# A hybrid decoder layer: four sums of squares in the column quarters of the array, and their rows spread by small transfers

## The chip, the cores and the metric

The kernel runs on the 8 NeuronCores of one Trainium2 chip, in two dies of four. Each core computes one batch element and exchanges nothing with the others. A time is the device time of the slowest core in microseconds (us); the median of the runs of the kernel before is 967.96 us. A core has TensorE (PE, matmuls from SBUF into the eight banks of PSUM), VectorE (DVE), ScalarE (ACT), GpSimd (POOL) and SyncE (SP, here only the issuer of transfers). Each works through its own list in order and waits on semaphores.

## The reference

For each of 8 sequences of 4096 positions with 1024 channels:

```python
xn = rms_norm(x, ln_g)
b_gate, c_gate, x_conv, g_conv, x_lru, g_lru = split(xn @ w_in)     # six times 1024 columns
y_conv = b_gate * conv_w3(c_gate * x_conv)
y_conv = headwise_rms_norm(y_conv, 8 heads of 128) * silu(g_conv)
u = conv_w4(x_lru) + bias
r, i = sigmoid(u @ w_a + b_a), sigmoid(u @ w_i + b_i)               # block-diagonal, 64 x 64
a = exp(8 * r * log_sigmoid(lam))
h_t = a_t * h_(t-1) + sqrt(1 - a_t^2) * (i * u)_t
y_lru = headwise_rms_norm(h, 16 heads of 64) * silu(g_lru)
out = rms_norm(x + concat(y_conv, y_lru) @ w_out, final_g)
```

`headwise_rms_norm` divides each head's values at a position by the root of their mean square (plus 1e-6) and multiplies by a learned gain. The matmuls of the kernel are in bf16 with sums in float32.

## The kernel before

Channels lie on the 128 partitions and positions along the free dimension. The sequence is cut in four blocks of 1024 positions, and a block in eight units of 128 channels, so there are NU = 32 units `u`, each with 1024 positions in two halves `i` of 512 (one PSUM bank each). A unit holds one conv head (128 channels) and two LRU heads (64 each). Every engine's program is one loop over `u`; I call one pass a slot, slots 1 to 8 the opening slots, slots 9 to 31 the steady ones.

In a slot PE makes the twelve projections `proj(u, q)` of the unit, eight accumulating matmuls of 512 columns each, in the order of `ORDER1` (opening) or `ORDER` (steady): X and XC are the LRU and conv inputs, GL and GC their gate paths, CC and BB the conv's c and b gates. Projection `q` uses bank `q % 4`, and waits until the engine that reads the bank's last content is done: `tap_x` for X, `copy_xc` for XC, `mul_c` for CC, `silu_l`/`silu_c` for GL/GC, `mul_b` for BB. In steady slots half 0 of XC thus waits for the first `mul_b` of the unit before. The gates R and I of the LRU are four matmuls from `lUH`, the bf16 cast of u (`cast_u`); in steady slots each is a pair of 64 x 64 pieces that lie in different quarters of the array. From slot 9 on PE also makes, for 128 positions of an earlier block, the two output halves of 16 matmuls (`out_half`). Output, gate and norm matmuls share the other four banks in rotation.

The norm of a unit is made one slot later. ACT squares the conv result into `cY2` (`sq_y`) and the scan's h into `lUH` (`sq_h`). PE multiplies the squares with a matrix of ones (`norm_conv`, 128 x 128) and with a block matrix of ones (`norm_lru`), so that each partition of a bank receives the sum of its own head: two matmuls of 512 columns for each. ACT takes Ln of each bank half (`ln_c`, `ln_l`) and Exp of -0.5 times that (`exp_c`, `exp_l`) into `cA` and `l4`, and DVE multiplies with it in `final_c` and `final_l`, which write the bf16 tile `Y` that the output matmuls read.

DVE's part of a slot: `add_out` (adds an output half to the residual row), `gate_c` and `gate_l` (products with the SiLU paths), the taps `tap_u` and `tap_c` of the two convolutions, `cast_u`, `mk_xn` (normalises an input row block), `iu` (i times u, waits for ACT's tanh), `mul_c`, `mul_b`, `drive`, the `scan`, `final_out`, and the two finals. SP issues in a slot: the transpose of a row block of `xn`, the load of the next x rows, a store of a finished output block and the load of a residual block. POOL casts the next unit's weights in by a 1.5 MB transfer when the last BB projection of the unit before is done.

Slot 32 has no projections. PE makes there the output halves of block 23, a first part of block 24 (the 14 products that need no channels of unit 31), and the norms of unit 31. Slot 33 begins with the first parts of 24 and 25 (three times 14 matmuls), and then the late products, which wait for both finals of unit 31.

## Time and profile before

| | |
|---|---|
| median of 3 runs | 967.96 us (967.92 to 968.32) |
| profiled execution, slowest of 8 cores | span 968.1 us (all cores 965.2 to 968.1) |
| granted TensorE clock, mean of a core | 0.997 to 0.999 |
| PE busy | 947.6 us, 98% |
| DVE, ACT, POOL busy | 773.1 (80%), 761.7 (79%), 146.0 (15%) |
| norm matmuls in the trace | 64 of `norm_conv`, 64 of `norm_lru` |
| SP's busiest transfers | x 28 x 512 KB, 4.2 us to land; residual 28 x 512 KB, 13.1 us |

The span is the time from the first to the last instruction. A matmul's duration in the trace (379 ns for 512 columns) is that of its passage; matmuls follow one another faster than that, so the distance between starts is the price of one. A bracket behind a row is the engine's idle time ahead of it and who ended it. A group "x8" gives the start of the first and the length from the first start to the last end.

### The profile page before, as it was taken

How to read it: one execution, taken by the hardware profiler on the slowest of the kernel's cores; microseconds unless marked ns; L12 is line 12 of the kernel's file. 1: busy time of each engine (PE TensorE's matmuls, PEld its weight loads, DVE VectorE, ACT ScalarE, POOL GpSimd, SP SyncE). 2: the span in 40 equal slices, each digit the busy share in tenths (PEclk: the TensorE clock that was granted, in tenths of full speed). 3: DMA queues.
4: the chain of work that ended last, by engine and by line, in shares of the span. 5: the costliest groups of instructions: out<-in, count | busy, mean ns of one | idle time of the engine just before them, and what ended most of it. 6: DMA issues, size and time to landing. Idle time of an engine off the chain costs nothing.

```text
span 968.1 us, 16378 instructions; the slowest of 8 cores (965.2 to 968.1 us)
## 1 busy us (share of the span) xinstructions
PE 947.6 (98%) x4560; PEld 427.4 (44%) x4560; DVE 773.1 (80%) x825; ACT 761.7 (79%) x1053; POOL 146.0 (15%) x274
## 2 busy tenths in 40 slices
...
GB/s 264 157 153 146 126 134 134 132 151 150 94 108 115 109 142 132 100 108 119 111 142 124 102 112 115 115 120 97 72 84 88 109 109 83 73 86 22 110 174 109
DMA packets 47464, 114.48 MB, mean 118 GB/s; under 512 B 28177, under 2 KB 28305, under 8 KB 43538
## 3 DMA queue, kind: packets, MB, share of 16 engines
...
q14 instruction: 45, 0.37, 0.1%
q10 hardware_dynamic: 432, 0.37, 0.1%
...
## 4 chain that ended last, share of the span: by engine, by line
PE 95%; DMA 1%; ACT 1%; issue 1%; DVE 0%; SPq 0%; POOL 0%; ACTq 0%; DVEq 0%; POOLq 0%
PE ps L447 67%; PE ps L539 23%; PE ps L508 1%; PE ps L503 1%; DMA Y<-x 1%; PE ps L494 1%; PE ps L497 1%; ACT junk L652 0%; SPq L249 0%; PE ps L460 0%; POOL sti L344 0%; DVE cB L943 0%; ACT l L736 0%; ACT sti L658 0%; DVE cB L949 0%
## 5 line engine op out<-in xcount | busy, mean ns | idle before, releaser
L447 PE MATMUL ps<-xnT,wbuf 128*128 128x512 bf16 x3056 | 677.9, 379 | 0.9 <-ACT l L683 0.5
L447 PEld LDWEIGHTS ps<-xnT,wbuf 128*128 128x128 bf16 x3056 | 296.9, 98 | 365.8 <-issue 12.7
L539 PE MATMUL ps<-wout,Y 128*128 128x512 bf16 x1024 | 229.0, 379 | 0.0
L539 PEld LDWEIGHTS ps<-wout,Y 128*128 128x128 bf16 x1024 | 100.2, 98 | 120.8
L908 DVE SCALAR_TENSOR_TENSOR l<-l,PAR,l 128x1024 f32<-128x1024 f32 x96 | 123.0, 1281 | 10.2 <-ACT l L683 3.7
L1040 DVE TENSOR_TENSOR xr<-ps,xr 128x512 f32<-128x512 f32 x56 | 38.5, 690 | 89.0 <-PE ps L539 89.0
L764 ACT ACTIVATE l<-ps,epsb 128x512 f32<-128x512 f32 x64 | 42.1, 696 | 73.0 <-PE ps L508 73.0
L349 POOL TENSOR_TENSOR sto<-sto,mhalf 128x1 f32<-128x1 f32 x31 | 30.5, 985 | 375.3 <-DVE sto L1012 375.3
L943 DVE SCALAR_TENSOR_TENSOR cB<-cA,PAR,cB 128x1024 f32<-128x1024 f32 x64 | 82.1, 1282 | 6.3 <-POOL cA L371 3.0
L994 DVE TENSOR_TENSOR_SCAN l<-l,HS 128x1024 f32<-128x1024 f32 x32 | 75.2, 2351 | 7.2 <-DVE l L986 7.2
L754 ACT ACTIVATE cA<-ps,epsb 128x512 f32<-128x512 f32 x64 | 40.5, 687 | 31.5 <-PE ps L503 31.5
L703 ACT ACTIVATE cSG<-ps 128x512 f32<-128x512 f32 x64 | 38.2, 596 | 28.5 <-PE ps L447 28.3
L980 DVE SCALAR_TENSOR_TENSOR l<-l,l 128x1024 f32<-128x1024 f32 x32 | 39.1, 1223 | 24.3 <-ACT l L718 24.3
L652 ACT ACTIVATE junk<-xin 128x1024 bf16<-128x1024 f32 x28 | 30.6, 1094 | 22.9 <-DVE xin L1040 22.9
L710 ACT ACTIVATE l<-ps,PAR 128x512 f32<-128x512 f32 x64 | 45.1, 706 | 2.0 <-PE ps L497 2.0
L683 ACT ACTIVATE l<-ps,PAR 128x512 f32<-128x512 f32 x64 | 46.3, 776 | 0.0
L344 POOL TENSOR_TENSOR sti<-sti,mhalf 128x1 f32<-128x1 f32 x24 | 28.7, 1198 | 115.1 <-DVE sti L1006 115.1
L986 DVE TENSOR_TENSOR l<-l 128x1024 f32<-128x1024 f32 x32 | 39.1, 1221 | 6.1 <-ACT l L730 5.0
L949 DVE TENSOR_TENSOR cB<-ps,cB 128x512 f32<-128x512 f32 x64 | 41.2, 685 | 3.2
L697 ACT ACT_TABLE_LOAD x32 | 41.1, 1283 | 3.4 <-PE ps L447 2.9
L929 DVE TENSOR_TENSOR cA<-ps,cB 128x512 f32<-128x512 f32 x64 | 41.7, 682 | 1.0 <-PE ps L447 0.9
L967 DVE SCALAR_TENSOR_TENSOR Y<-cSG,PAR,cA 128x1024 bf16<-128x1024 f32 x32 | 41.0, 1282 | 0.7
...
## 6 DMA issues: line engine op xcount, KB each, us to landing
...
xin<-x SPq DMA_DIRECT2D x28, 512.0 KB, 4.2
xr<-x SPq DMA_DIRECT2D x28, 512.0 KB, 13.1
out<-xr SPq DMA_DIRECT2D x27, 512.0 KB, 3.0
Y<-x SPq DMA_DIRECT2D x8, 512.0 KB, 11.6
wout<-w_out_r POOLq DMA_DIRECT2D x8, 512.0 KB, 15.0
l<-w_in_r SPq DMA_DIRECT2D x4, 512.0 KB, 14.0
out<-xin SPq DMA_DIRECT2D x4, 512.0 KB, 2.7
```

Source lines behind the costliest of these rows:

```text
L447: last = h.matmul(b, lhsT=wbuf[s][:, kk, k, :], rhs=xnT[m % 2][:, k, half(i)], start=(k == 0), stop=(k == NK - 1))
L539: last = h.matmul(bank[b], lhsT=y_block(m, t, c), rhs=wout[:, c, half(i)], start=(c == 0), stop=(c == 15))
L683: h.activation(out=l2[u % 2][:, half(i)], in_=pbank(u, "X", i), func=AF.Identity, scale=PW(j, P_LW + 3), bias=PW(j, P_LB)).then_inc(a_U, 1)
L697: h.activation(out=l5[u % 2][:, half(i)], in_=pbank(u, "GL", i), func=AF.Silu).then_inc(a_SL, 1)
L710: h.activation(out=l3[:, half(i)], in_=bank[abank("R", n)], func=AF.Tanh, scale=0.5, bias=PW(u % 8, P_BAH)).then_inc(a_TR, 1)
L764: h.activation(out=l4[:, half(i)], in_=bank[abank("NL", n)], func=AF.Ln, scale=1.0 / 64, bias=epsb[:]).then_inc(a_LL, 1)
L908: h.scalar_tensor_tensor(out=b[:], in0=l1[:, 3 - k:TS + 3 - k], scalar=PW(j, P_LW + 3 - k), in1=b[:], op0=ALU.mult, op1=ALU.add).then_inc( ...
L929: h.tensor_tensor(out=cA[:, 2 + i * H:2 + (i + 1) * H], in0=pbank(u, "CC", i), in1=cB[:, half(i)], op=ALU.mult).then_inc(v_CX, 1)
L943: h.scalar_tensor_tensor(out=cB[:], in0=cA[:, 2 - k:TS + 2 - k], scalar=PW(j, P_CW + 2 - k), in1=cB[:], op0=ALU.mult, op1=ALU.add).then_in ...
L949: h.tensor_tensor(out=cB[:, half(i)], in0=pbank(u, "BB", i), in1=cB[:, half(i)], op=ALU.mult).then_inc(v_Y, 1)
L967: h.scalar_tensor_tensor(out=y_of(m, 0, j), in0=tiles8(cSG[u % 2][:]), scalar=PW(j, P_CG), in1=tiles8(cA[:, 0:TS]), op0=ALU.mult, op1=ALU. ...
L994: h.tensor_tensor_scan(out=l2[u % 2][:], data0=l3[:], data1=l4[:], initial=HS[:, j:j + 1], op0=ALU.mult, op1=ALU.add).then_inc(v_H, 1)
```

## The change

The two norm matrices `ones` and `blk` become one tile `nrm` of 2 x 32 columns: the first 32 columns are ones, of the second 32 the first 16 sum the upper 64 partitions and the last 16 the lower 64, times 2 (so that one scale of 1/128 serves both norms). `norms` issues four matmuls with 32 weight columns into the four partition quarters of one bank: conv half 0, conv half 1, LRU half 0, LRU half 1. One Ln and one Exp of 128 x 512 on ACT (`rstd_norms`) turn the bank into the tile `R4`. The rows of `R4` are copies of one another within a quarter (within 16 rows for the LRU heads). SP then spreads them to full tiles by transfers inside SBUF (`spread_norms`): 8 of 32 rows x 2 KB into `RC` for the conv norm, and, when `gate_l`, `save_h` and `sq_h` have released the scan's tile, 16 of 16 rows x 2 KB into `l2`. The finals wait for these transfers (`d_RC`, `d_RL`).

With it go: one group instead of two on PE, behind projection 4 in opening slots, behind projection 3 in the others; `final_c` behind `iu` (opening) or `final_out` (steady), `final_l` behind the last `tap_c`; a single `xn` buffer (with `lUH` as the second for the first eight blocks); `cY2` also takes the unused squares of `square_row`, in place of `junk`.

```diff
-    def norm_conv(h, u, i):
-        b = aux_free(h, "NC", 2 * u + i)
+    def norms(h, u):
+
+        b = aux_free(h, "N", u)
         h.wait_ge(a_Y2, u + 1)
-        h.matmul(bank[b], lhsT=ones[:], rhs=cY2[:, half(i)], start=True, stop=True).then_inc(e_NC, 1)
-
-    def norm_lru(h, u, i):
-        b = aux_free(h, "NL", 2 * u + i)
         h.wait_ge(a_H2, u + 1)
-        h.matmul(bank[b], lhsT=blk[:], rhs=lUH[:, half(i)], start=True, stop=True).then_inc(e_NL, 1)
+        last = None
+        for j in range(4):
+            last = h.matmul(bank[b][j * 32:(j + 1) * 32, :], lhsT=nrm[:, j // 2, :],
+                            rhs=(cY2, lUH)[j // 2][:, half(j % 2)], start=True, stop=True)
+        last.then_inc(e_N, 1)
...
+    def spread_norms(h, u):
+
+        if not 0 <= u < NU:
+            return
+        l2u = l2[u % 2]
+        h.wait_ge(a_RN, u + 1)
+        if u >= 1:
+            h.wait_ge(v_NC, u)
+        for q in range(4):
+            for i in range(2):
+                h.dma_start(out=RC[q * 32:(q + 1) * 32, half(i)], in_=R4[i * 32:(i + 1) * 32, :]).then_inc(d_RC, 16)
+        h.wait_ge(v_HM, u + 1)
+        h.wait_ge(p_HS, u + 1)
+        h.wait_ge(a_H2, u + 1)
+        for q in range(8):
+            for i in range(2):
+                r = 64 + 32 * i + 16 * (q // 4)
+                h.dma_start(out=l2u[q * 16:(q + 1) * 16, half(i)], in_=R4[r:r + 16, :]).then_inc(d_RL, 16)
+
...
         for u in range(NU + 9):
+            spread_norms(h, u - 1)
             transpose_x(h, u + 8)
             load_x(h, u + 10)
...
-    def ln_c(h, u, i):
...
-    def exp_l(h, u):
-        h.wait_ge(a_LL, 2 * u + 2)
-        h.activation(out=l4[:], in_=l4[:], func=AF.Exp, scale=-0.5).then_inc(a_RL, 1)
+    def rstd_norms(h, u):
+
+        h.wait_ge(e_N, u + 1)
+        if u >= 1:
+            h.wait_ge(d_RC, 128 * u)
+            h.wait_ge(d_RL, 256 * u)
+        h.activation(out=R4[:], in_=bank[abank("N", u)], func=AF.Ln, scale=1.0 / 128, bias=epsb[:]).then_inc(a_LN, 1)
+        h.wait_ge(a_LN, u + 1)
+        h.activation(out=R4[:], in_=R4[:], func=AF.Exp, scale=-0.5).then_inc(a_RN, 1)
...
     def final_c(h, u):
         m, j = divmod(u, 8)
-        h.wait_ge(a_RC, u + 1)
+        h.wait_ge(d_RC, 128 * (u + 1))
...
     def final_l(h, u):
         m, j = divmod(u, 8)
-        h.wait_ge(a_RL, u + 1)
+        h.wait_ge(d_RL, 256 * (u + 1))
```

On PE, in a steady slot, from behind the gates of one unit to the next gates; before (`ones` and `blk` are the norm matrices, `wout` the output weights):

```order
L447 MATMUL ps<-xnT1,wbuf1 128x512 x40
L447 MATMUL ps<-xnT1,wbuf0 128x512 x24
L539 MATMUL ps<-wout,Y 128x512 x16
L503 MATMUL ps<-cY2,ones 128x512 x2
L447 MATMUL ps<-xnT1,wbuf0 128x512 x8
L539 MATMUL ps<-wout,Y 128x512 x16
L508 MATMUL ps<-lUH,blk 128x512 x2
L447 MATMUL ps<-xnT1,wbuf0 128x512 x24
```

and now (`nrm` is the shared norm matrix):

```order
L474 MATMUL ps<-xnT1,wbuf1 128x512 x40
L474 MATMUL ps<-xnT1,wbuf0 128x512 x24
L567 MATMUL ps<-wout,Y 128x512 x16
L474 MATMUL ps<-xnT1,wbuf0 128x512 x8
L534 MATMUL ps<-cY2,nrm 32x512 x2
L534 MATMUL ps<-lUH,nrm 32x512 x2
L567 MATMUL ps<-wout,Y 128x512 x16
L474 MATMUL ps<-xnT1,wbuf0 128x512 x24
```

The two norm groups have become one, between the third-bank projection and the second output half.

On DVE, in a steady slot, from the last cast to `mul_b` (L949 before, L948 now); before, with the semaphores that each waits for:

```order
L967 SCALAR_TENSOR_TENSOR Y<-cSG0,PAR,cA 128x1024 [waits a_RC,v_YM,e_O]
L975 SCALAR_TENSOR_TENSOR Y<-l5_0,PAR,l4 128x1024 [waits a_RL,v_HM,e_O]
L1012 TENSOR_SCALAR sto0<-sto0 128x1 [waits a_SQ]
L980 SCALAR_TENSOR_TENSOR l4<-l4,l2_1 128x1024 [waits a_TI]
L929 TENSOR_TENSOR cA<-ps,cB 128x512 [waits e_CC,a_XC,v_NC,p_HC]
L929 TENSOR_TENSOR cA<-ps,cB 128x512 [waits e_CC,a_XC]
L937 TENSOR_SCALAR cB<-cA,PAR 128x1024 [waits v_CX]
L1048 SCALAR_TENSOR_TENSOR xr0<-xr0,sto0,fgb 128x1024 [waits p_PO]
L943 SCALAR_TENSOR_TENSOR cB<-cA,PAR,cB 128x1024 [waits p_HA,v_CV]
L943 SCALAR_TENSOR_TENSOR cB<-cA,PAR,cB 128x1024 [waits v_CV]
L949 TENSOR_TENSOR cB<-ps,cB 128x512 [waits e_BB,v_CV] x2
L986 TENSOR_TENSOR l4<-l4,l1 128x1024 [waits a_M,v_IU]
```

and now:

```order
L1011 TENSOR_SCALAR sto0<-sto0 128x1 [waits a_SQ]
L979 SCALAR_TENSOR_TENSOR l4<-l4,l2_1 128x1024 [waits a_TI]
L928 TENSOR_TENSOR cA<-ps,cB 128x512 [waits e_CC,a_XC,p_HC]
L928 TENSOR_TENSOR cA<-ps,cB 128x512 [waits e_CC,a_XC]
L936 TENSOR_SCALAR cB<-cA,PAR 128x1024 [waits v_CX]
L1047 SCALAR_TENSOR_TENSOR xr0<-xr0,sto0,fgb 128x1024 [waits p_PO]
L966 SCALAR_TENSOR_TENSOR Y<-cSG0,PAR,RC 128x1024 [waits d_RC,v_YM,e_O]
L942 SCALAR_TENSOR_TENSOR cB<-cA,PAR,cB 128x1024 [waits p_HA,v_CV]
L942 SCALAR_TENSOR_TENSOR cB<-cA,PAR,cB 128x1024 [waits v_CV]
L974 SCALAR_TENSOR_TENSOR Y<-l5_0,PAR,l2_0 128x1024 [waits d_RL,v_HM,e_O]
L948 TENSOR_TENSOR cB<-ps,cB 128x512 [waits e_BB,v_CV] x2
```

The finals (the rows that write `Y`) stood right behind the cast; they now stand on either side of the two last taps of the conv, ahead of `mul_b`.

On DVE, in an opening slot, from the last tap of u to the conv taps; before (L929 and L928 are `mul_c`, L1001 and L1000 `gate_l`):

```order
L967 SCALAR_TENSOR_TENSOR Y<-cSG0,PAR,cA 128x8x128 [waits a_RC,v_YM]
L916 CAST lUH<-l2_1 128x1024 [waits v_U,e_NL]
L929 TENSOR_TENSOR cA<-ps,cB 128x512 [waits e_CC,a_XC,v_NC,p_HC]
L1001 TENSOR_TENSOR l5_0<-l2_0,l5_0 128x1024 [waits v_H,a_SL]
L1006 TENSOR_SCALAR sti4<-sti4 128x1 [waits a_SQ]
L1027 SCALAR_TENSOR_TENSOR xn1<-xin1,sti3,lng 128x1024 [waits p_PI,d_T1]
L975 SCALAR_TENSOR_TENSOR Y<-l5_0,PAR,l4 128x8x128 [waits a_RL,v_HM]
L929 TENSOR_TENSOR cA<-ps,cB 128x512 [waits e_CC,a_XC]
L937 TENSOR_SCALAR cB<-cA,PAR 128x1024 [waits v_CX]
L943 SCALAR_TENSOR_TENSOR cB<-cA,PAR,cB 128x1024 [waits p_HA,v_CV]
L980 SCALAR_TENSOR_TENSOR l4<-l4,l2_1 128x1024 [waits a_TI]
```

and now:

```order
L1000 TENSOR_TENSOR l5_0<-l2_0,l5_0 128x1024 [waits v_H,a_SL]
L916 CAST lUH<-l2_1 128x1024 [waits v_U,e_N]
L928 TENSOR_TENSOR cA<-ps,cB 128x512 [waits e_CC,a_XC,p_HC]
L1005 TENSOR_SCALAR sti4<-sti4 128x1 [waits a_SQ]
L1026 SCALAR_TENSOR_TENSOR xn<-xin1,sti3,lng 128x1024 [waits p_PI,d_T0]
L928 TENSOR_TENSOR cA<-ps,cB 128x512 [waits e_CC,a_XC]
L936 TENSOR_SCALAR cB<-cA,PAR 128x1024 [waits v_CX]
L942 SCALAR_TENSOR_TENSOR cB<-cA,PAR,cB 128x1024 [waits p_HA,v_CV]
L979 SCALAR_TENSOR_TENSOR l4<-l4,l2_1 128x1024 [waits a_TI]
L966 SCALAR_TENSOR_TENSOR Y<-cSG0,PAR,RC 128x8x128 [waits d_RC,v_YM]
L942 SCALAR_TENSOR_TENSOR cB<-cA,PAR,cB 128x1024 [waits v_CV]
L974 SCALAR_TENSOR_TENSOR Y<-l5_0,PAR,l2_0 128x8x128 [waits d_RL,v_HM]
```

`gate_l` took `final_c`'s place ahead of the cast, and nothing but the statistics and `mk_xn` now stands between the two `mul_c`; both finals stand behind `iu`.

On SP, the issues of one steady slot now (before, the first four rows were not there):

```order
L302 DMA RC<-R4 32x512 [waits a_RN,v_NC]
L302 DMA RC<-R4 32x512 x7
L309 DMA l2_1<-R4 16x512 [waits v_HM,p_HS,a_H2]
L309 DMA l2_1<-R4 16x512 x15
L269 DMA_TRANSPOSE xnT0<-xn 128x8x128 [waits v_XN,d_T1]
L257 DMA xin0<-x 128x1024 [waits v_XN]
L290 DMA out<-xr1 128x1024 [waits v_F]
L283 DMA xr1<-x 128x1024 [waits d_o1]
```

## Rows read from the trace of the kernel before

**Rows 1.** The page, busy us of each engine, its share, its instructions.

```profile
PE 947.6 (98%) x4560; PEld 427.4 (44%) x4560; DVE 773.1 (80%) x825; ACT 761.7 (79%) x1053; POOL 146.0 (15%) x274
```

**Rows 2.** Timeline of TensorE, steady slot of unit 18: start, us, engine, line, operation, names, count.

```profile
394.96 13.99 PE L447 MATMUL ps<-xnT,wbuf 128*128 128x512 bf16 x64
408.79 3.62 PE L539 MATMUL ps<-wout,Y 128*128 128x512 bf16 x16
...
418.29 5.34 PE L447 MATMUL ps<-xnT,wbuf 128*128 128x512 bf16 x24
423.56 0.40 PE L494 MATMUL ps<-lUH,gw 64*64 64x512 bf16 x2
...
423.80 0.38 PE L494 MATMUL ps<-lUH,gw 64*64 64x512 bf16 x2
...
424.12 3.20 PE L447 MATMUL ps<-xnT,wbuf 128*128 128x512 bf16 x14
```

**Rows 3.** Timeline of VectorE in the same slot; brackets: idle before, and what ended it.

```profile
397.64 1.23 DVE L980 SCALAR_TENSOR_TENSOR l<-l,l 128x1024 f32<-128x1024 f32 x1 [0.64 <-ACT l L718]
...
402.34 2.67 DVE L943 SCALAR_TENSOR_TENSOR cB<-cA,PAR,cB 128x1024 f32<-128x1024 f32 x2 [0.21 <-POOL cA L371]
405.11 1.29 DVE L949 TENSOR_TENSOR cB<-ps,cB 128x512 f32<-128x512 f32 x2
...
422.42 1.28 DVE L967 SCALAR_TENSOR_TENSOR Y<-cSG,PAR,cA 128x1024 bf16<-128x1024 f32 x1
423.62 1.28 DVE L975 SCALAR_TENSOR_TENSOR Y<-l,PAR,l 128x1024 bf16<-128x1024 f32 x1
```

**Rows 4.** Timeline of ScalarE in the same slot: the gates' tanh.

```profile
424.35 0.69 ACT L710 ACTIVATE l<-ps,PAR 128x512 f32<-128x512 f32 x1
...
425.40 1.28 ACT L718 ACTIVATE l<-ps,PAR 128x512 f32<-128x512 f32 x2
```

**Rows 5.** Timeline of TensorE in the opening slots of units 7 and 8.

```profile
198.48 0.81 PE L497 MATMUL ps<-lUH,gw 128*128 128x512 bf16 x3
199.13 1.89 PE L447 MATMUL ps<-xnT,wbuf 128*128 128x512 bf16 x8
...
220.93 0.81 PE L497 MATMUL ps<-lUH,gw 128*128 128x512 bf16 x3
```

**Rows 6.** Timeline of VectorE in the opening slot of unit 7.

```profile
201.53 0.68 DVE L929 TENSOR_TENSOR cA<-ps,cB 128x512 f32<-128x512 f32 x1
...
208.86 1.23 DVE L986 TENSOR_TENSOR l<-l 128x1024 f32<-128x1024 f32 x1 [0.69 <-ACT l L730]
...
219.18 0.68 DVE L916 CAST lUH<-l 128x1024 bf16<-128x1024 f32 x1
```

**Rows 7.** Timeline of SyncE at the start; then DMA issues: KB each, median us to landing.

```profile
1.46 0.37 SPq L249 DMA_DIRECT2D Y<-x  x1
1.88 0.42 SPq L286 DMA_DIRECT2D l<-w_in_r  x1
...
xr<-x SPq DMA_DIRECT2D x28, 512.0 KB, 13.1
...
out<-xin SPq DMA_DIRECT2D x1, 256.0 KB, 2.1
...
idb<-ident_bf ACTq DMA_DIRECT2D x1, 32.0 KB, 2.4
```

**Rows 8.** Timelines of TensorE, VectorE and ScalarE in slot 32.

```profile
905.67 0.59 PE L503 MATMUL ps<-cY,ones 128*128 128x512 bf16 x2
...
909.99 52.40 PE L539 MATMUL ps<-wout,Y 128*128 128x512 bf16 x242
...
903.28 2.35 DVE L994 TENSOR_TENSOR_SCAN l<-l,HS 128x1024 f32<-128x1024 f32 x1 [0.24 <-DVE l L986]
...
905.78 1.06 ACT L747 ACTIVATE lUH<-l 128x1024 bf16<-128x1024 f32 x1 [2.06 <-DVE l L994]
```

**Rows 9.** The page's groups of instructions: the Ln of 512 columns.

```profile
L754 ACT ACTIVATE cA<-ps,epsb 128x512 f32<-128x512 f32 x64 | 40.5, 687 | 31.5 <-PE ps L503 31.5
```

More of the change, by code:

```diff
@@ L74, in build_program @@
     xr = [sb("xr%d" % i, [128, D], F32) for i in range(2)]
-    xn = [sb("xn%d" % i, [128, D], BF16) for i in range(2)]
-    junk = sb("junk", [128, D], BF16)
+    xn = sb("xn", [128, D], BF16)
     st_i = [sb("sti%d" % i, [128, 4], F32) for i in range(8)]
@@ L144, in build_program @@
     d_ox = [sem("d_ox%d" % i) for i in range(2)]
+    d_RC, d_RL = (sem("d_" + k) for k in ("RC", "RL"))
     NINI = 7
@@ L240, in build_program, with xn_of @@
     tiles8 = lambda ap: ap.rearrange("p (a t) -> p a t", t=128)
+    def xn_of(g):
+        return lUH if g < 8 and g % 2 else xn
     def load_x(h, g):
@@ L298, in sp_program @@
             load_w(h, kind)
-        h.dma_start(out=ones[:], in_=ones_d).then_inc(d_nrm, 16)
-        h.dma_start(out=blk[:], in_=blk_d).then_inc(d_nrm, 16)
+        h.dma_start(out=nrm[:].rearrange("p a c -> p (a c)"), in_=nrm_d).then_inc(d_nrm, 16)
         load_x(h, 8)
@@ L514, in transposes @@
         for k in range(NK):
-            last = h.transpose(out=bank_bf[b][:, k * 128:(k + 1) * 128], in_=xn[g % 2][:, k * 128:(k + 1) * 128],
+            last = h.transpose(out=bank_bf[b][:, k * 128:(k + 1) * 128], in_=xn_of(g)[:, k * 128:(k + 1) * 128],
                                identity=idb[:])
@@ L639, in square_row @@
             h.wait_ge(a_SQ, n)
+        if way == "out":
+            h.wait_ge(e_N, min(g + 9, NU))
+        elif g >= 10:
+            h.wait_ge(e_N, g - 9)
         if way == "in":
@@ L776, in end_act @@
         h.wait_ge(a_SQ, len(squares))
[L777 removed]
+        h.activation(out=cY2[:, half(0)], in_=last_x[:, half(0)], func=AF.Square, accum_out=st[:, 0:1]).then_inc(a_last, 1)
         h.wait_ge(a_last, 1)
```

127 lines of the change are left out of this document (47 added, 80 removed).

## The prediction

> **What bounds the kernel now.** I read the page's busy shares and its chain first: TensorE (PE) is busy 98% of the span, DVE (VectorE) 80%, ACT (ScalarE) 79% [rows 1], and the chain is PE nearly throughout. Busy share alone says little for a pipelined engine, so I went to the timeline of PE in one slot and looked for gaps: from the first matmul behind the gates of a unit (394.96) to the next such one (424.12) there are 29.16 us and no idle bracket [rows 2]. In the opening slots (units 1 to 8, no output matmuls) gates start at 198.48 and 220.93: 22.45 us for 104 matmuls, a pitch of 0.216 us, again no gap [rows 5]. So today each us taken off PE is a us of the kernel, as long as the others keep up. Whether they do is the question, so the rest is read from the loops between engines: DVE must free PSUM banks and cast for the gates, ACT squares and takes Ln and Exp.
>
> **Array time.** Before, the four norm matmuls of a unit cost 4 x 0.216 = 0.86 us. After, four 32-column matmuls stand in one bank's four quarters. No row shows that shape; the nearest are the gates, 64x64 pieces of the array. The 24 matmuls ahead of them start at 418.29, so a plain successor would start at 418.29 + 24 x 0.216 = 423.47; the gates start at 423.56 (0.09 to change over), their second group of four 0.24 later, and the next plain matmul 0.32 after that [rows 2]. A single group should cost 0.09 + 0.32 = 0.41. Bounds: 0.22 if nothing is lost at a change; 4 x 0.216 + 0.2 = 1.06 if quarters that all stream 128 rows do not overlap. I take 0.41: 0.45 less per unit, 14.4 us over 32 units if PE remained the bound everywhere.
>
> The Trainium skill (TensorE: Matmul & The Clock Gate, Part 3) has four packed tiles last one matmul plus about 4 ns each; TensorEngine Tiling (Array Packing), Key Properties, says that changing the tiling mode drains the array. The gates' 0.09 and extra 0.10 at their two ends agree with the second. By the first alone the group would add about 0.23, and the forecast below would be some 4 us lower (0.18 in 22 slots).
>
> **Steady slots (10 to 31).** ACT loses four Ln and two Exp and gains one of each at 512 columns; it is not late here any more. DVE does the same work, but both final products move from before `iu` to behind `final_out` and `tap_c(2)`, that is in front of `mul_b`, which frees the bank of XC half 0 of the next unit. Before, they ran in time in which DVE would have waited for ACT's tanh; there they cost nothing. Now, with the gates' start (423.56, less the slot of 29.16: 394.40) as zero:
> - XC half 0 of the next unit starts 8 matmuls ahead of 408.79, at 407.06, so at 12.66 [rows 2]; nothing between changes.
> - `iu` starts today at 397.64, 3.24 [rows 3], because ACT was behind. With ACT free, tanh R starts when the gate is out, 0.40 + 0.13 = 0.53, and 2.45 later `iu` can start (today 424.35 to 426.80, which is 397.64 a slot on [rows 3, 4]): 2.98, 0.26 earlier.
> - `iu` to the start of the first `mul_b` is 405.11 - 397.64 = 7.47 [rows 3]. Two finals of 1.20 (422.42 to 423.62 [rows 3]) come on top; the halo wait of 0.21 and 0.08 in front of `tap_c(1)`, and the 0.18 between dependent operations in front of `mul_b`, are covered by them: +1.93. `mul_b` ends at 2.98 + 7.47 + 1.93 + 0.68 = 13.06, PE sees it about 0.15 later (ACT starts at 905.78 on a scan that ends at 903.28 + 2.35 = 905.63 [rows 8]): 13.21.
>
> PE then stands 13.21 - 12.66 = 0.55 us at that bank. It had gained 0.45. Net +0.10 a slot, 22 slots: **+2.2**. Bounds: -0.45 (no stall) to +0.4 a slot (another 0.3 of handoffs). In slot 9 DVE comes from the opening order and is in time: **-0.45**.
>
> The transfers do not decide here: the reciprocal roots are ready some 7 us ahead of the next gates, RL's 16 transfers (the LRU rows into `l2`) wait for `gate_l` about 2 us ahead of them, and `final_l` comes 11 us behind the gates.
>
> **Opening slots (2 to 8).** Here DVE is nearly full and the order does more. `gate_l` and `final_l` no longer stand before the second `mul_c`, so DVE arrives there before PE has made it: CC half 1 ends at 199.13 + 1.89 = 201.02, 2.54 behind the gates at 198.48 [rows 5], plus 0.17 for the handoff = 2.71 (DVE is there at about 1.7 and idles 1 us; before it started at 201.53, 3.05, unhindered [rows 6]). From there the loop back to the next gates is DVE's alone: to `drive` 208.86 - 201.53 less its wait of 0.69 = 6.64 [rows 6]; + 2.40 for the finals - 0.18; `drive` to cast 219.18 - 208.86 = 10.32; `gate_l` instead of `final_c` ahead of the cast - 0.06; cast 0.68; handoff 0.14. Sum 22.65, against 22.45 today, while PE alone would need 22.00. The 0.69 goes since ACT is earlier, and is paid again as the wait for CC. +0.20 x 7 slots = **+1.4**. Bounds: -0.45 a slot (PE bound) and, with a late transfer, the first rival.
>
> **Transfers.** SyncE (SP) issues 8 + 16 transfers a unit, one after another, ahead of the transpose and the load of x. Plain issues behind one another start 0.42 apart (1.46 to 1.88 [rows 7]). The nearest landing of a 32 KB transfer is 2.4 us [rows 7]; bounds are the 2.1 of a larger store on an idle queue and, beside a weight load, the 13.1 of the residual rows [rows 7]. In an opening slot norms start 5.5 ahead of the gates, their result (0.40), a handoff (0.15), Ln of 0.69 [rows 9] and an Exp of the same size, 1.35 for both, end at -3.6, so the last of 24 issues starts at -3.5 + 23 x 0.42 = 6.2 and lands at 8.6. `final_l` stands at 2.71 + (6.64 - 1.29 to the first `mul_b`) + 1.02 = 9.08: half a us to spare. I cost it at nothing. The transpose and the x load start about 4 us later than now; the buffers are asked for a slot later.
>
> The Trainium skill (DMA: Bandwidth & Descriptors, Rules for kernel authors) speaks against such transfers: coalesce, under 64 KB one pays mostly overhead. These have 64 and 32 KB. The 2.4 us for 32 KB agree; its fixed cost of about 2.0 us (stated for the other issue path) would take 0.3 off the tail below.
>
> **The tail.** This is the largest term. In slot 32 PE has only output matmuls. The conv norm at 905.67 did not need the LRU's squares; the LRU norm came 3.9 us later. Now one group needs both. Squares end today at 905.78 + 1.06 = 906.84 [rows 8]; the scan before them moves with `mul_b`, here by 2.40 - 0.18 - 0.26 = 1.96 (today's slot has no halo wait), so PE may start at 906.84 + 1.96 + 0.15 = 908.95: 3.2 us idle behind 905.67 + 0.09. Then: results 0.40, handoff 0.15, Ln and Exp 1.35: 910.85. RC's 8 issues end at 914.3. The output half behind the group runs from 909.27 for 3.62 [rows 2], and then `add_out` (0.7, as `mul_b`) and `gate_l` (1.2) end at 914.9, so the 16 RL issues begin at 914.9, the last at 914.9 + 15 x 0.42 = 921.2, landing 923.6; `final_l` 1.28, handoff 0.15: the late part of the output products starts at 925.1. Today it starts 42 matmuls behind 909.99 [rows 8], at 919.05. PE has 58 matmuls to cover 909.27 to 921.8 and then stands 3.3. **+6.0**, bounds 4.5 (0.34 an issue, 2.1 landing) and 9.
>
> **Sum.** -0.45 + 2.2 + 1.4 + 6.0 = +9.15. The profiled span is 968.1, which would make 977.25; the median of the runs is 967.96, a tenth lower: **977.1 us**. The start (slots 0 and 1) keeps its pace: slot 1's gates already wait for the cast.
>
> **Rivals.**
> - *Late rows in the opening slots.* RL's last transfer lands after DVE's `final_l`. For it: only 0.5 us of slack, 24 issues each paying any slip, and DMA engines busy with weights until about 1.5 us behind the gates. Against: RL's issues come mostly behind that. At 0.49 an issue and 3.1 to land the wait is 7.8 + 3.1 - 9.08 = 1.8 us, in 7 slots 12.7, and 1.5 more in the tail: 991. Chance 0.17.
> - *Quarters run one after another.* 1.06 a group: +0.65 in each steady slot, hidden in the opening ones by DVE's loop: 977.1 + 23 x 0.65 = 992. Against: the gates overlap four at a time; for: their operands stand in half the rows. The change would then not do what it says. Chance 0.07.
> - *PE stays the bound (faster).* If `mul_b` is ready by 12.66 in the steady slots, PE keeps its 0.45. It decides at 0.55 us in a DVE chain of ten operations: ACT's tanh starting earlier, or a final that fills a wait that I count as work. Then 22 x -0.45 instead of +2.2, opening slots perhaps also at 22.2: 977.1 - 12.1 - 3 = 962. For it: DVE as a whole idles 20% of the span. Against: most of that idle time lies behind `scan`, where it waits for output matmuls, and not in the stretch from `iu` to `mul_b`. Chance 0.14.
> - The forecast: 0.62, its own range 971 to 985.
>
> **Numbers.** A difference under 0.2% (1.9 us) can't be told from none. Faster than 966.0: 0.14 of the third rival less a little, 0.13. Within 966.0 to 969.9: its edge and the lowest part of the forecast, 0.09. Slower: 0.78. Range 966 to 989: it leaves out most of the faster case and of the two slow ones.
>
> **What would show it.** On the timeline of PE: a 32-column group every slot with about 0.41 to the next plain matmul (0.22 or 1.06 refute it); an idle bracket of about 0.5 released by DVE `mul_b` in front of XC half 0 in each steady slot; two gaps of about 3 us near 908 to 925, released by ACT's square and DVE's `final_l`. On DVE: an idle of 1 us released by PE before the second `mul_c` in opening slots, gates 22.65 apart; steady gates 29.25 apart. `final_c` and `final_l` should show no idle released by a transfer, save in slot 32; SP's issues 0.42 apart. Wrong if gates come 28.7 apart in the steady slots, or 24 in the opening ones.

## The result, and the profile after

The changed kernel takes **1207.8 us** (median of 4 runs, 1199.0 to 1221.7), the kernel before beside it 967.9 us (967.8 to 968.3): a ratio of **1.244** (95% interval 1.238 to 1.251). Forecast were 977.1 us, range 966 to 989. The sign was right, the size wrong by 231 us. Now and then the cores of one die get a lower clock and a run takes longer than its fellows; ratios leave such runs out, and where a time below is of one run, its second was such a run.

The profiled execution has a span of 1201.1 us, 233.0 more than that of before. Its page, where [rows 1] had PE at 98%: the first row is the busy time of each engine, the next two are PE's busy share and granted clock in 40 slices (tenths), then the chain of waits by engine and by line.

```profile
PE 969.3 (81%) x4471; PEld 424.1 (35%) x4560; DVE 770.8 (64%) x825; ACT 681.1 (57%) x925; POOL 151.7 (13%) x274
...
PE   5957755685469969797889696996979999999978
...
PEclk9978877887789989899989798998989999999989
...
SPq 31%; PE 29%; DMA 22%; issue 8%; ACT 6%; DVE 3%; DVEq 0%; ACTq 0%; POOL 0%; POOLq 0%
SPq L309 20%; PE ps L474 17%; PE ps L567 11%; DMA l<-R 11%; SPq L302 10%; DMA out<-xr 7%; DMA xnT<-xn 3%; DVE cB L948 1%; DMA Y<-x 1%; ACT R L777 1%; ACT R L779 1%; DVE cSG L954 1%; ACT L747 1%; SPq L269 1%; ACT l L747 1%
```

DVE does what it did and ACT does less. The chain is no longer PE's: SP's two lines that issue the rows' transfers (L302 for RC, L309 for RL into `l2`) hold 30% of it, their landings another 11%. The list of waits of the kernel after (engine, line, what ended the wait: us in total, times, longest us) and SP's own list, its last two lines, say who stands and for what:

```profile
ACT cY L764 <- DVE cB L948: 199.5, 31, 16.3
DVE Y L974 <- DMA l<-R: 177.2, 18, 15.8
PE ps L474 <- DVE cB L948: 163.7, 27, 15.6
...
SPq L297 <- ACT R L779: 272.2, 25, 16.6
SPq L276 <- DMA out<-xr: 160.6, 26, 13.7
```

`final_l` (L974) waits for RL's rows, 18 times and up to 15.8 us; `mul_b` (L948) stands behind it, and PE, which wants the bank that `mul_b` frees, and ACT, which squares its result, stand behind that. SP's own waits are for the exponential (L779), its normal wait for work, and for stores to land ahead of the next residual load (L276): 160.6 us, where the kernel before has 72.0.

The first full opening slot, timelines of SP, DVE and PE (start, us, engine, line, operation, names, count, and in brackets the idle time before it):

```profile
58.54 5.27 SPq L302 DMA_DIRECT2D RC<-R  x8
64.03 10.98 SPq L309 DMA_DIRECT2D l<-R  x16
75.17 5.55 SPq L269 DMA_TRANSPOSE xnT<-xn  x1
...
70.15 1.28 DVE L966 SCALAR_TENSOR_TENSOR Y<-cSG,PAR,RC 128x1024 bf16<-128x1024 f32 x1 [1.19 <-DMA RC<-R]
85.86 1.29 DVE L974 SCALAR_TENSOR_TENSOR Y<-l,PAR 128x1024 bf16<-128x1024 f32 x1 [13.23 <-DMA l<-R]
...
62.14 0.84 PE L524 MATMUL ps<-lUH,gw 128*128 128x512 bf16 x3
...
87.89 8.12 PE L474 MATMUL ps<-xnT,wbuf 128*128 128x512 bf16 x24 [14.34 <-DVE cB L948]
95.94 0.39 PE L534 MATMUL ps<-cY,nrm 128*32 128x512 bf16 x2
...
96.27 5.35 PE L474 MATMUL ps<-xnT,wbuf 128*128 128x512 bf16 x23
...
101.47 0.81 PE L524 MATMUL ps<-lUH,gw 128*128 128x512 bf16 x3
```

Three things to read. The 16 issues take 10.98 us, so they start **0.69 apart** on average. The last starts near 64.03 + 15 x 0.69 = 74.4 and DVE is released at 85.86: it took **some 11.4 us to land**. And PE, after idling 14.34 us, makes 24 matmuls in 8.12 us, which took 5.34 in [rows 2]: its granted clock from 87.9 to 96 is 0.65 of the full one, so for part of that stretch it was granted 1.2 and not 2.4 GHz. Gates come at 62.14 and 101.47, 39.33 apart, where [rows 5] had 22.45.

What makes the landing late is seen on POOL. Its weight load is issued in the middle of SP's sixteen, and in such a slot the last `l<-R` is in some 2 us behind that load. The first line below is POOL's in this slot, the other two are all landings of the two transfers (us min/median/max, `l<-R` first, then `wbuf`):

```profile
70.65 0.58 POOL L361 DMA_DIRECT2D wbuf<-w_in_r  x1 [4.17 <-PE ps L474]
...
DMA to landing us min/median/max: 1.9/2.0/12.6
...
DMA to landing us min/median/max: 10.5/12.2/15.1
```

Half of the row transfers land in 2.0 us; those that are under way with a weight load take up to 12.6.

By distance of the gates (first matmul of one unit's to the next's), before to after: units 2 to 9, 184.9 to 315.2 us (**+130.3**); the 16 slots to unit 25, 466.4 to 556.5 (**+90.1**); the last six, 29.15 to 29.36 a slot (+1.2); the end behind the last gates, 78.1 to 91.1 (**+13.0**). The start gives back 1.6. Of the 16 slots, eight take 37 to 42 and eight 29.3 to 30.0, mostly in turn. Two neighbours, SP's sixteen, then DVE and POOL:

```profile
515.95 10.97 SPq L309 DMA_DIRECT2D l<-R  x16
...
546.53 10.87 SPq L309 DMA_DIRECT2D l<-R  x16
...
528.57 1.29 DVE L974 SCALAR_TENSOR_TENSOR Y<-l,PAR 128x1024 bf16<-128x1024 f32 x1 [0.68 <-DMA l<-R]
...
563.74 1.29 DVE L974 SCALAR_TENSOR_TENSOR Y<-l,PAR 128x1024 bf16<-128x1024 f32 x1 [5.81 <-DMA l<-R]
...
526.54 0.57 POOL L361 DMA_DIRECT2D wbuf<-w_in_r  x1 [1.19 <-PE ps L474]
556.58 0.57 POOL L361 DMA_DIRECT2D wbuf<-w_in_r  x1 [1.19 <-PE ps L474]
```

In the first, the weight load is issued 0.4 us before the last row transfer has been (526.92), and the rows come just in time. In the second SP itself began late, at 541.34, behind a store that had to land before `load_r` (L276); the weight load was issued 0.8 us before the end of the sixteen, and `final_l` stood 5.81 us.

Five of the last six slots load weights too, and their rows are in time. SP has no transpose and no load of x to issue there any more; it begins its sixteen 1.0 to 1.4 us ahead of the gates (1021.80 in this slot), and they are out before the weight load is issued:

```profile
1020.42 10.00 SPq L309 DMA_DIRECT2D l<-R  x16
...
1031.71 0.58 POOL L361 DMA_DIRECT2D wbuf<-w_in_r  x1 [3.58 <-PE ps L474]
```

So a weight load does not by itself hold the rows up; it does so where it starts among the sixteen issues.

### The profile page after: what moved, and what is told of

The parts are those of the page before. It is cut to its first block, busy times and chain, and to the rows that moved or that the text cites. A ratio compares the mean times of both kernels' runs of the same rounds, so it can differ in the third digit from the quotient of the medians.

```text
span 1201.1 us, 16823 instructions; the slowest of 8 cores (1176.3 to 1201.1 us)
## 1 busy us (share of the span) xinstructions
PE 969.3 (81%) x4471; PEld 424.1 (35%) x4560; DVE 770.8 (64%) x825; ACT 681.1 (57%) x925; POOL 151.7 (13%) x274
## 4 chain that ended last, share of the span: by engine, by line
SPq 31%; PE 29%; DMA 22%; issue 8%; ACT 6%; DVE 3%; DVEq 0%; ACTq 0%; POOL 0%; POOLq 0%
SPq L309 20%; PE ps L474 17%; PE ps L567 11%; DMA l<-R 11%; SPq L302 10%; DMA out<-xr 7%; DMA xnT<-xn 3%; DVE cB L948 1%; DMA Y<-x 1%; ACT R L777 1%; ACT R L779 1%; DVE cSG L954 1%; ACT L747 1%; SPq L269 1%; ACT l L747 1%
## 5 line engine op out<-in xcount | busy, mean ns | idle before, releaser
L474 PE MATMUL ps<-xnT,wbuf 128*128 128x512 bf16 x2985 | 706.0, 392 | 201.9 <-DVE cB L948 163.7
L474 PEld LDWEIGHTS ps<-xnT,wbuf 128*128 128x128 bf16 x3056 | 300.9, 100 | 587.4 <-issue 258.1
L567 PE MATMUL ps<-wout,Y 128*128 128x512 bf16 x1006 | 234.6, 388 | 8.9 <-DVE Y L974 7.7
L974 DVE SCALAR_TENSOR_TENSOR Y<-l,PAR 128x1024 bf16<-128x1024 f32 x32 | 41.0, 1283 | 177.3 <-DMA l<-R 177.2
L567 PEld LDWEIGHTS ps<-wout,Y 128*128 128x128 bf16 x1024 | 100.3, 100 | 135.5 <-issue 26.3
L764 ACT ACTIVATE cY<-cB 128x1024 bf16<-128x1024 f32 x32 | 33.8, 1056 | 199.5 <-DVE cB L948 199.5
L724 ACT ACTIVATE cSG<-ps 128x512 f32<-128x512 f32 x64 | 38.2, 596 | 74.4 <-PE ps L474 74.4
L712 ACT ACTIVATE cB<-ps 128x512 f32<-128x512 f32 x64 | 38.2, 604 | 71.2 <-DVE cSG L954 68.6
L376 POOL TENSOR_TENSOR sto<-sto,mhalf 128x1 f32<-128x1 f32 x31 | 30.5, 984 | 328.6 <-DVE sto L1011 328.6
L409 POOL COPY HS<-l 128x1 f32<-128x1 f32 x32 | 12.3, 383 | 393.0 <-DVE l L993 393.0
L928 DVE TENSOR_TENSOR cA<-ps,cB 128x512 f32<-128x512 f32 x64 | 41.9, 684 | 20.4 <-PE ps L474 20.4
L675 ACT ACTIVATE cY<-xin 128x1024 bf16<-128x1024 f32 x28 | 29.8, 1064 | 32.3 <-DVE xin L1039 32.3
L675 ACT ACTIVATE cY<-xr 128x1024 bf16<-128x1024 f32 x27 | 28.5, 1057 | 32.3 <-DVE xr L1039 32.3
L696 ACT ACTIVATE l<-ps 128x512 f32<-128x512 f32 x64 | 35.1, 594 | 17.6 <-PE ps L474 16.4
## 6 DMA issues: line engine op xcount, KB each, us to landing
xin<-x SPq DMA_DIRECT2D x28, 512.0 KB, 10.2
```

Source lines behind the costliest of these rows:

```text
L474: last = h.matmul(b, lhsT=wbuf[s][:, kk, k, :], rhs=xnT[m % 2][:, k, half(i)], start=(k == 0), stop=(k == NK - 1))
L567: last = h.matmul(bank[b], lhsT=y_block(m, t, c), rhs=wout[:, c, half(i)], start=(c == 0), stop=(c == 15))
L675: h.activation(out=cY2[:], in_=buf, func=AF.Square, accum_out=acc[:, 0:1]).then_inc(a_SQ, 1)
L928: h.tensor_tensor(out=cA[:, 2 + i * H:2 + (i + 1) * H], in0=pbank(u, "CC", i), in1=cB[:, half(i)], op=ALU.mult).then_inc(v_CX, 1)
L974: h.scalar_tensor_tensor(out=y_of(m, 1, j), in0=tiles8(l5[u % 2][:]), scalar=PW(j, P_LG), in1=tiles8(l2[u % 2][:]), op0=ALU.mult, op1=ALU. ...
```

## Experiments

All ratios are to the kernel before, run in the same session on the same chip.

### The quarters without the transfers

```diff
-            spread_norms(h, u - 1)
-        h.wait_ge(d_RC, 128 * (u + 1))     # final_c
+        h.wait_ge(a_RN, u + 1)
-        h.wait_ge(d_RL, 256 * (u + 1))     # final_l
+        h.wait_ge(a_RN, u + 1)
```

> The changed kernel without its 24 transfers a unit: RC is filled with ones once and final_l multiplies with the scan's own tile, so the rows of the norms are left out of the output; everything else stays, the finals' places on VectorE too. Theory A (the whole excess over my forecast is the transfers: 0.69 us an issue where I took 0.42, and their landing beside the weight load): the terms of the forecast that have nothing to do with transfers remain, 968 - 0.45 + 2.2 + 1.4 + 2.7 in slot 32 = 974, gates 29.25 apart in steady slots and 22.65 in opening ones. Rival B (the new order on VectorE, the single xn buffer or the column tiles cost much by themselves): over 1000.

**976.5 us** (975.9 to 977.9), ratio 1.008 (1.006 to 1.010). Gates 22.6 apart in the opening slots and 29.3 in steady ones. Everything in the forecast's sum but the transfers is in this kernel, and it loses 0.8%, some 7 us. PE's timeline, a steady slot's bank and the end:

```profile
407.83 1.89 PE L474 MATMUL ps<-xnT,wbuf 128*128 128x512 bf16 x8 [0.39 <-DVE cB L947]
...
911.36 0.61 PE L534 MATMUL ps<-cY,nrm 128*32 128x512 bf16 x2 [2.89 <-ACT lUH L769]
```

### The finals back in their old places

On top of the last one, `final_c` and `final_l` stand where the kernel before has them:

```diff
+                final_c(h, u - 1)
                 cast_u(h, u)
...
-                final_c(h, u - 1)
                 tap_c(h, u, 2)
-                final_l(h, u - 1)
```

> As the kernel without transfers, and both finals at the places on VectorE that they had before (so it has the shared norm group, the one Ln and Exp, and nothing else of the price). It shows what the column quarters save by themselves. Theory A: 0.45 us a unit where TensorE is the bound again, gates 28.7 and 22.0 apart, and a gap of 1.3 us in slot 32: 968 - 13.5 + 1 = about 956. Rival (the quarters' drain or the lost slack eats it): 966 to 970.

**957.0 us** (956.2 to 957.3), ratio 0.987 (0.985 to 0.989); gates 22.0 and 28.7 apart. So the quarters do save 0.43 a slot (29.15 - 28.72 and 22.45 - 22.02), even in the opening. Moving the finals behind `iu` and the taps takes back 0.55 to 0.6 a slot and 3.3 us in the end, 19.5 in all. The finals had been moved because their rows come later.

### No weight load from unit 2 on

```diff
-                cast_w(h, u + 2)
```

> The changed kernel with all 24 transfers a unit, without the reload of the input weights from unit 2 on (units 0 and 1's weights are used again, so the projections are not the reference's). It takes away the 1.5 MB that the transfers meet on the DMA engines. Theory A1 (issue time alone): the last of RL's issues still starts 16.5 us behind the roots, so opening slots stay 5 to 7 us over 22.6; landing 2 us after: opening slots about 29, steady ones 29.5 to 31, in all 1020 to 1050. Theory A2 (issue time is harmless, the landing behind the weight load is all): 975 to 985. If neither the issues nor the weights matter: 1200.

**1041.4 us**, ratio 1.075 (1.072 to 1.077). Opening slots 28.0 to 30.0, steady ones 29.3, now and then 29.7 to 30.8. SP's issues are nearly as slow as before (15 in 9.67 us, 0.64 each), but their landings (6.2 us at most, 12.6 before) and DVE's waits shrink:

```profile
134.53 1.29 DVE L975 SCALAR_TENSOR_TENSOR Y<-l,PAR 128x1024 bf16<-128x1024 f32 x1 [4.43 <-DMA l<-R]
...
DVE Y L975 <- DMA l<-R: 47.2, 11, 8.9
```

This is within the 1020 to 1050 of theory A1. Beside the 976.5 without transfers: the transfers by themselves cost 65 us, 52 of them in the gates of units 2 to 9, and meeting the weight loads costs the other 166. The 166 holds more than the landing of the rows: SP's waits for stores (160.6 us in the change) are 104.1 here, and the mean granted clock of the slowest core is 0.973 and not 0.910.

### A quarter of the bytes

The same 24 transfers carry 128 columns and not 512 each:

```diff
-h.dma_start(out=l2u[q * 16:(q + 1) * 16, half(i)], in_=R4[r:r + 16, :])
+h.dma_start(out=l2u[q * 16:(q + 1) * 16, i * H:i * H + 128], in_=R4[r:r + 16, 0:128])
```

> The changed kernel with the same 24 issues a unit, each of 128 columns (512 B rows) instead of 512, so three quarters of each root row are not spread. Theory A (the number of issues and the packets' turns behind the weight load decide, not the bytes): issues still start 0.69 apart, time within 3% of the changed kernel, 1170 to 1210. Rival (bytes or port time decide): under 1050, and issues nearer to 0.4 apart.

**1220.5 us**, ratio 1.259 (1.252 to 1.267), a little above the 1170 to 1210 expected and no better than the change itself. The sixteen issues still take as long, and the rows land as late (up to 12.1 us):

```profile
63.12 11.80 SPq L309 DMA_DIRECT2D l<-R  x16
```

So the bytes are not what costs. The partitions that a transfer touches are the same here; that it is the number of transfers, and not of partitions, is seen in the kernel by DRAM below, where one load that fills all 128 partitions of RC holds SP 0.39 us and the eight copies held it 5.

### RC's transfers on ScalarE's queue

```diff
         h.activation(out=R4[:], in_=R4[:], func=AF.Exp, scale=-0.5).then_inc(a_RN, 1)
+        for q in range(4):
+            for i in range(2):
+                h.dma_start(out=RC[...], in_=R4[...]).then_inc(d_RC, 16)
```

> After, with RC's eight transfers a unit issued from ScalarE's queue, right behind the exponential, RL's sixteen from SP as they are. If the 0.69 us from issue to issue is what one queue's sequencer takes, ScalarE is held some 5 us a slot ahead of its next square, and SP's sixteen start 5 us sooner: final_l's wait shrinks by up to 5 us a slot and ScalarE's chain to the gates grows by 5; sum 1150 to 1230 us. If the pitch is a limit of something that all queues share, SP's sixteen slow down beside ScalarE's eight and nothing is gained: 1205 to 1260.

**1067.5 us** (1065.9 to 1069.1), ratio 1.102 (1.099 to 1.104): 140 us under the change, far below the range that I had given it. ACT's and SP's timelines in one steady slot, and what is left of DVE's wait:

```profile
529.66 6.73 ACTq L780 DMA_DIRECT2D RC<-R  x8
536.54 1.28 ACT L713 ACT_TABLE_LOAD   x1 [7.00 <-issue]
...
534.42 9.79 SPq L304 DMA_DIRECT2D l<-R  x16
...
DVE Y L975 <- DMA l<-R: 5.9, 2, 5.6
```

SP and POOL in an opening slot (gates at 198.15):

```profile
196.72 10.11 SPq L304 DMA_DIRECT2D l<-R  x16
...
209.15 0.58 POOL L356 DMA_DIRECT2D wbuf<-w_in_r  x1 [4.87 <-PE ps L469]
```

The two queues issue side by side, so the pitch belongs to a queue: SP's is 0.61 here, and ACT's, 0.84 in this slot while both issue, has a median of 0.63 over the run, as SP's has in the change. `final_l`'s wait falls from 177.2 to 5.9 us. In its place ACT is held, 7.0 us in this slot: steady slots are now 30.5 to 33.4 apart, opening ones 25.5 to 26.3 but for one of 32.3. In the opening slot shown the sixteen start 1.4 us ahead of the gates, where the change has them 1.9 behind, and are out 8.7 us behind them, and the weight load is issued only after that. The Trainium skill (DMA: Bandwidth & Descriptors, Rules for kernel authors) says that spreading transfers over issuing engines brings no bandwidth and "only saves sequencer issue time". This run agrees on issue time, and it was what was short here: the second queue is worth 140 us; the landings' median stays 2.0 us for `l<-R`. It does not measure bandwidth.

### The issues alone, in the kernel before

```diff
+                h.wait_ge(a_RC, u)
...
+                for q in range(4):
+                    for i in range(2):
+                        h.dma_start(out=RD[...], in_=lng[...]).then_inc(d_S, 16)
...
+                h.wait_ge(d_S, 384 * (u - 1) + 128)
+                for q in range(8):
...
```

> The kernel before, with 24 SBUF to SBUF transfers a unit added on SP's queue at the places where the kernel after has them, 896 B a partition into a tile that nobody reads; no engine waits for them. Theory A (the loss comes by the wait of the finals for late rows): the queue is held 16.6 us a slot, transposes and loads have room left in most slots; 968 to 990 us. Theory B (the loss comes by what stands behind the 24 issues on SP: transposes, loads of x, stores, whose lateness reaches PE): 1020 us or more, with PE waiting for xnT.

**1111.0 us** (one run; seven cores' spans 1042 to 1057, one 1110). Theory B, and more than I had thought: 24 transfers for which no computing engine waits cost 75 to 143 us. The waits are other ones than in the change: the loads and transposes of x that stand behind the issues on SP.

```profile
SPq L315 <- DMA RD<-lng: 118.0, 32, 15.6
...
ACT junk L668 <- DMA xin<-x: 85.3, 12, 17.7
PE ps L463 <- DMA xnT<-xn: 48.9, 3, 23.8
```

But the experiment holds more than issues. Its edit lets SP itself wait in each slot until the first eight of its transfers have landed (L315: 118.0 us in all, up to 15.6), which the change does not do. So it shows that lateness on SP's queue reaches PE and ACT by the loads of x; what the issues alone would cost the kernel before is not shown. In the change, where the waits for rows stretch the slots, PE waits for xnT 3 times, 32.4 us, next to the 163.7 behind `mul_b`.

### The rows by DRAM, four transfers

```diff
+        h.dma_start(out=rows_d[8 * (u % 2):8 * (u % 2) + 8, :], in_=R4[0:128:16, :]).then_inc(d_RS, 16)
...
+        h.dma_start(out=RC[:].rearrange("p (a t) -> p a t", t=512),
+                    in_=bass.AP(rows_d.tensor, row, [[0, 128], [2 * 512, 2], [1, 512]])).then_inc(d_RC, 16)
+        for q in range(2):
+            h.dma_start(out=RL[q * 64:(q + 1) * 64, :]..., in_=...).then_inc(d_RL, 16)
```

> After, but the rows go round by four transfers a unit in place of 24: eight rows of R4 (now bf16) are stored to a scratch in DRAM by one transfer, and three loads read them back with a partition step of zero, one into RC and two into a bf16 tile RL of its own, so that neither waits for gate_l or the squares of h. The finals stand where DVE idled: behind the scan in steady slots (2.54 us idle there in the run with the finals back and no transfers), between the second mul_b and drive in the opening slots. Theory A (the 24 issues at 0.69 us are the loss, on the queue and in the waits behind it): four issues of 0.7 us, SP free for the other transfers, two landings of 2 to 6 us that end before the finals; gates 22.0 to 22.6 apart in the opening, 28.7 to 28.9 in steady slots, 956 to 966 us. Theory B (any transfer on the way from the exponential to the finals comes behind the weight load's packets): two landings in a chain make it worse, rows 15 to 25 us late in the opening, gates over 28 there, over 1050 us.

**990.2 us** (989.5 to 991.2), ratio 1.022 (1.020 to 1.024): 218 us of the 240 are back, but it is not the 956 to 966 expected. The steady slots are as hoped, 28.7 apart with the finals behind the scan, save two of 31.7 and 29.3. The opening's are not: 22.8 to 27.2, 17.8 us over the kernel before together. The end costs 8.0 more; there PE stands 5.34 us for the `final_l` of unit 30, which comes behind the scan of unit 31. SP and DVE in an opening slot:

```profile
134.97 0.60 SPq L317 DMA_DIRECT2D rows<-R  x1
140.34 1.28 SPq L271 DMA_TRANSPOSE xnT<-xn  x1
...
142.73 0.39 SPq L303 DMA_DIRECT2D RC<-rows  x1
143.16 1.27 SPq L306 DMA_DIRECT2D RL<-rows  x2
...
148.66 1.28 DVE L976 SCALAR_TENSOR_TENSOR Y<-cSG,PAR,RC 128x1024 bf16<-128x1024 f32 x1 [0.78 <-DMA RC<-rows]
150.46 1.28 DVE L984 SCALAR_TENSOR_TENSOR Y<-l,PAR,RL 128x1024 bf16<-128x1024 f32 x1 [0.51 <-DMA RL<-rows]
```

A load of the rows takes 3.3 to 8.8 us to land (median 5.8), and the finals in front of `drive` push the scan late. Part of the lateness is SP's order: the loads of the rows stand behind the transpose, which waits for `xn`, so in this slot they are issued 7.8 us behind the store. Whether the opening slots have room for the round trip with the loads ahead of the transpose was not tried.

### The same with final_c behind iu

```diff
                 iu(h, u)
+                final_c(h, u - 1)
                 tap_c(h, u, 2)
                 mul_b(h, u, 0)
                 mul_b(h, u, 1)
-                final_c(h, u - 1)
                 final_l(h, u - 1)
```

> As the kernel with the rows by DRAM, but in the opening slots final_c stands behind iu and final_l between the second mul_b and drive: drive then has 1.28 us ahead of it in place of 2.56, and mul_b comes 1.28 us later. Theory A: within 4 us of its sibling, 956 to 966 us, whichever of scan (ScalarE's squares of h) or mul_b (the bank of PE) is the tighter. Theory B: final_c waits for rows 4 us earlier than its sibling's, so it loses more, over 1060 us.

**1007.7 us**, ratio 1.040 (1.038 to 1.042). The opening slots are 25.2 to 29.7 apart, 2.1 more each than its sibling's, steady ones the same 28.7. It is neither "within 4 us" nor over 1060: `final_c` meets its rows earlier and the slots grow, as theory B says, but by 2 us each and not by ten.

### The rows last in SP's order

```diff
-            spread_norms(h, u - 1)
             transpose_x(h, u + 8)
             load_x(h, u + 10)
+            spread_norms(h, u - 1)
```

> After, with each slot's transpose of xn and load of x issued on SP's queue ahead of the 24 transfers of the rows, not behind them. Theory A (most of the loss is the finals' wait for the rows): the rows come 5 to 8 us later still, since the transpose waits for xn behind the second mul_c's neighbours, so 1230 us or more. Theory B (most of the loss is what stands behind the 24 issues on SP's queue and reaches PE as late columns of x): the 32 us for which PE waited for xnT go, and the time falls to 1100 to 1170 us.

**1377 us** (one run). The wait for xnT is gone from PE's list, and the kernel is some 170 us slower still: gates 39 to 44 apart in the opening, 43 to 45 in the steady slots that have a transpose. The finals' waits, and SP's for `xn`:

```profile
DVE Y L974 <- DMA l<-R: 243.4, 24, 15.2
...
DVE Y L966 <- DMA RC<-R: 91.5, 23, 16.7
...
SPq L264 <- DVE xn L1026: 509.1, 24, 32.1
```

SP stands for `xn` with the rows' transfers behind it, so they go out behind the gates in every such slot. In the change, then, the rows' own lateness decides, and what stands behind them on the queue is second. The size of the loss here is that of the new wait for `xn` and no measure of the old one.

### Shared only where there is room

Units 0 to 7 and the last of each block of eight are normalized as in the kernel before; the other 21 share the array, their rows by DRAM, their finals behind the scan.

```diff
+    new = lambda u: 8 <= u < NU and u % 8 != 7
...
+            if late:
+                final_c(h, u - 1)
+                final_l(h, u - 1)
```

> A version meant to beat both kernels. Units 0 to 7 (whose finals stand in the opening slots, bound by VectorE) and the last unit of each block of eight are normalized as in the kernel before: four matmuls, no transfer. The other units from 8 on share the array by quarters, and their rows go by DRAM (one store, three loads), with the finals behind the scan, where VectorE waits for TensorE anyway. Theory A (in the run with all units by DRAM the steady slots were 28.7 apart and the opening lost 27 us to rows and to drive behind the finals): opening slots 22.0 to 22.6, steady slots 28.7 where the unit shares and 29.15 where it does not, the end as in the kernel before; 21 shared units by 0.45 us save 9: 956 to 962 us. Theory B (the transfers cost the steady slots something that the gates' distance does not show, such as a late load in the end): 966 or more.

**968.5 us**, ratio 0.9986 (0.9974 to 0.9998). The last gates stand at 881.1, 8.9 us ahead of the kernel before, and the end gives 8.2 of it back. PE in slot 32:

```profile
899.25 5.88 PE L606 MATMUL ps<-wout,Y 128*128 128x512 bf16 x14 [5.34 <-DVE Y L1061]
```

The output product that fills this slot needs the blocks up to unit 30, and unit 30's `final_l` now stood behind the scan of unit 31. One more unit as before:

```diff
-    new = lambda u: 8 <= u < NU and u % 8 != 7
+    new = lambda u: 8 <= u < NU - 2 and u % 8 != 7
```

> The mixed kernel, with unit 30 normalized as in the kernel before too, so that 20 units share and not 21. In the mixed kernel's slot 32 TensorE waited 5.3 us for final_l of unit 30, which stood behind the scan of unit 31 (PE L606, 899.25, idle 5.34 before it). Theory A: that wait, and the 7.6 us by which the squares of unit 31 came late behind it, was what ate the 9 us by which its last gate came earlier than in the kernel before; gone, 962 to 964 us, 0.5% under the kernel before. Theory B: the gain is eaten elsewhere in the end (the last outs, stores): 966 to 969 us, no change.

**961.0 us** (960.8 to 961.4, 5 runs), ratio **0.992** (0.990 to 0.993): a full kernel that beats both, the kernel before by 0.8%. PE's wait is gone (the end is 78.1 us long, as before), and in the steady slots DVE does both finals where it idled for the output product:

```profile
494.53 1.26 DVE L1053 SCALAR_TENSOR_TENSOR Y<-cSG,PAR,RC 128x1024 bf16<-128x1024 f32 x1
495.71 1.28 DVE L1061 SCALAR_TENSOR_TENSOR Y<-l,PAR,RL 128x1024 bf16<-128x1024 f32 x1
497.15 0.69 DVE L1126 TENSOR_TENSOR xr<-ps,xr 128x512 f32<-128x512 f32 x1 [0.17 <-PE ps L606]
```

## Why the prediction was wrong

- **Array time: right.** The group stands at 95.94 and the next plain matmul at 96.27; with the 0.09 ahead of it 0.42, forecast 0.41. The run with the finals back keeps 0.43 in every slot.
- **Steady slots: engines right within 0.2, transfers missed.** PE idles 0.39 at XC half 0, released by `mul_b` (forecast 0.55); gates 29.3 apart without transfers, forecast 29.25. In the change the last six slots and eight of the 16 before them show it; the other eight were hit by the transfers. "The transfers do not decide here" was wrong, by 90 us: it set the rows' issues against `final_l` without their pitch and without the weight load, which is issued some 10 us behind the gates.
- **Opening slots: right without the transfers.** 22.6 apart (22.65), DVE idle 1.03 us before the second `mul_c`, released by PE (1 us). With them the slots took 39, and the sign that I had named for "wrong", 24, was passed by far.
- **The tail: first half right, second missed.** The wait for the squares was 2.89 (3.2). `final_l` held PE 7.74 us and not 3.3, since RC's eight and RL's sixteen issues took 4.95 and 9.99 us, 0.62 each and not 0.42. Most of the rest is the clock, which the forecast had at full: behind that idle PE was granted 0.72 of it from 1149 to 1160. The tail cost 13.0, forecast 6.0, bounds 4.5 to 9.
- **Transfers: this step failed.** I costed them at nothing, with half a us of slack in an opening slot. Two terms were wrong. The *issue pitch*: 0.42, read from two loads at the start [rows 7], was 0.62 to 0.69 for 16 to 32 partitions of SBUF to SBUF. Over 23 steps that is 6 us; the run without weight loads shows what it comes to: opening slots of 28 to 30 us, and 65 us in all. The *landing*: 2.4 us was right for those that fly alone (median 2.0). I had named 13.1 beside a weight load as the bound, and then set it aside with "RL's issues come mostly behind that"; at the real pitch they meet the next weight load, issued 8.5 us behind the gates (70.65 - 62.14), and the last takes 11.4. The sum for the slot above: last issue 12.3 and not 6.2 behind the gates, landing 23.7 and not 8.6; less the 0.5 of slack, 14.6 against 13.23 + 1.19 = 14.4 of idle on DVE. At the forecast pitch the last issue, 6.2 behind the gates, would have been ahead of that load, so by this arithmetic the pitch is the error that let the late landing in; the run with RC's transfers on ScalarE's queue, where the sixteen are out before the load and land in time, bears it out.
- **After-effects that I had not priced.** PE, left idle, was granted 0.81 of the full clock from 60 to 280 us and 0.91 up to 900 (1.00 before), which is how 22.6 + 14.4 = 37.0 came to be 39.3 in the slot above: DVE's cast is done at 99.2, and PE, slowed, is at the gates only at 101.47. And SP, with some 16 us of row issues a slot, began its next rows late behind stores (L276, 160.6 us), which carried lateness into half of the 16 steady slots to unit 25.
- **The rival "late rows in the opening slots"** had the mechanism, at a chance of 0.17, and was undersized: 1.8 us a slot instead of 14. It took its landing 0.7 above the 2.4 and not at the bound of 13.1 that I had written down. The range should have reached that bound: at the forecast pitch the rows would be in at 6.2 + 13.1 = 19.3, which is 10.2 behind the place of `final_l` at 9.1, in seven slots 72 us and a time near 1050. That is still far under 1208. Of the other rivals, neither quarters in series nor PE as the bound came about. That the sign came out right owes nothing to the step that decided: the forecast's 9 us of loss came from the finals' places and the tail. As far as the transfers go it was luck.

What stays open: why one of these copies holds SP 0.59 us (median, 0.63 from start to start) and one 512 KB load of residual rows 0.34 (the number of bytes is ruled out); why the copies land so late beside a weight load; and how much of the loss is the clock alone, since no run held it fixed.
